# Two attention heads to a step: a hybrid decoder layer on one Trainium2 core

### Which function is being tuned?

```python
def forgetting_attention(q, k, v, f_logit):
    c = cumsum(log_sigmoid(f_logit), axis=1)
    ...
    s = einsum('bqhd,bkhd->bhqk', q_i, k) * scale
    s = s + c_i[..., None] - cT[:, :, None, :]
    s = where(pos_k[None, :] <= pos_q[:, None], s, -inf)
    p = softmax(s, axis=-1)
    return einsum('bhqk,bkhd->bqhd', p, v)

def block_sparse_attention(q, k, v):
    # blocks of 256 keys, top 3 of them; with 512 tokens there are two blocks
    ...
    p = softmax(concatenate([s_sel, s_own], axis=-1), axis=-1)
    ...

def mixer(x, ...):
    (fq, fk, fv, ff, gq, gk, gv, ga, gr, mq, mk, mv, gates) = split(x @ w_in, SPLIT_POINTS, axis=-1)
    y_fox, y_gla, y_moba = ...
    ys = stack([y_fox, y_gla, y_moba], axis=2)
    up = einsum('bsnc,ncd->bsnd', ys, w_branch)
    g = sigmoid(gates.reshape(B, S, N_BRANCH, D_MODEL))
    merged = sum(g * up, axis=2)
    return merged @ w_out
```

### What was edited?

Heads 2p and 2p+1 of a branch are taken together, for the same block of queries, so 16 steps take the place of 32. A step does the scores of both heads (banks 4 and 5), then the causal terms of both, the transposes of the pair before (banks 6 and 3, one for each head), two thirds of a gate tile, and last the products of the pair before with the values, in turns of the two heads, which write the lower and the upper 64 partitions of bank 7. Products of a pair now come in the same step as its transposes. The 12 gate tiles of the stage use banks 0 and 1 alone. The transposes of the GLA branch (`carry(3)`) come behind the first three fills instead of the first one. The four sigmoids over the gates come behind the last step instead of being spread over the last four.

```diff
--- before.py
+++ after.py
@@ -86,15 +86,28 @@
          ("tok", 10), ("carry", 2)] + [("tok", n) for n in range(11, 16)]
 POOL_MIX = ()
 UNITS = 2 * HEADS * TT
-A_STEPS = UNITS + 2
+PAIRS = UNITS // 2
+FILLS = [range(0, 3), range(3, 6)] + [range(2 * n + 2, 2 * n + 4) for n in range(2, PAIRS + 1)]
+GATES_IN = 12
 LATE = [("up", 0), ("up", 1)]
 for q in range(3):
     LATE += [("gate", 12 + 4 * q + i) for i in range(4)] + [("up", 2 * q + 2), ("up", 2 * q + 3)]
 
 
 def unit(u):
-    branch, h, qt = u // (HEADS * TT), (u // TT) % HEADS, u % TT
-    return branch, h, qt
+
+    branch, pair, qt = u // (HEADS * TT), (u // (2 * TT)) % 2, u % (2 * TT) // 2
+    return branch, 2 * pair + u % 2, qt
+
+
+def tile_bank(mt):
+
+    return (mt - GATE) % 2 if GATE <= mt < GATE + GATES_IN else mt % 4
+
+
+def gates_after(step):
+
+    return [f // 3 for f in FILLS[step] if f % 3 == 2]
 
 
...
@@ -583,13 +595,15 @@
                 c, j = chunk_of(mt)
                 if ks[0] == 0:
                     weights(c)
-                    if mt >= 4:
-                        pe.wait_ge(proj_read, mt - 3)
+                    if GATE <= mt < GATE + GATES_IN:
+                        pe.wait_ge(proj_read, mt - 1)
+                    elif mt >= 4:
+                        pe.wait_ge(proj_read, max(mt - 3, GATE + GATES_IN) if mt > GATE + GATES_IN else mt - 3)
                 for k in ks:
                     if mt == SMALL:
                         pe.wait_ge(x_lo, k // 2 + 1)
                     o = (j * KT + k) * P
-                    last = split3(bank[mt % 4][:, :], w_hi[c % 2][:, o:o + P], w_lo[c % 2][:, o:o + P],
+                    last = split3(bank[tile_bank(mt)][:, :], w_hi[c % 2][:, o:o + P], w_lo[c % 2][:, o:o + P],
                                   xT_hi[:, k, :], xT_lo[:, k, :], k == 0, k == KT - 1)
                 if ks[-1] == KT - 1:
                     last.then_inc(used if j == 1 or mt == SMALL else first_tile, 1)
@@ -674,44 +688,56 @@
             pe.wait_ge(crow_in, 16 * HEADS)
             pe.wait_ge(pool_ready, 2)
             pe.wait_ge(y_scaled, 1)
-            for s in range(FILL_STEPS):
-                if s == 1:
-                    carry(3)
-                if s < UNITS:
-                    branch, h, qt = unit(s)
-                    if s >= 2:
-                        pe.wait_ge(exp_done, s - 1)
-                    n = (qt + 1) * P
+            def scores(n):
+
+                if n:
+                    pe.wait_ge(exp_done, 2 * n)
+                k_cols = (unit(2 * n)[2] + 1) * P
+                for u in (2 * n, 2 * n + 1):
+                    branch, h, qt = unit(u)
                     a = h % 2 * DH
                     q, k = (f_q[0:DH + 1, h, :], f_k[0:DH + 1, h, :]) if branch == 0 else (
                         m_q[a:a + DH, h // 2, :], m_k[a:a + DH, h // 2, :])
-                    pe.matmul(bank[4 + s % 2][:, 0:n], q[:, qt * P:(qt + 1) * P], k[:, 0:n], start=True, stop=True)
-                    pe.matmul(bank[4 + s % 2][:, qt * P:n], ident_b, causal, start=False, stop=True,
+                    pe.matmul(bank[4 + u % 2][:, 0:k_cols], q[:, qt * P:(qt + 1) * P], k[:, 0:k_cols], start=True, stop=True)
+                for i in range(2):
+                    pe.matmul(bank[4 + i][:, k_cols - P:k_cols], ident_b, causal, start=False, stop=True,
                               skip_group_check=True).then_inc(score_done, 1)
-                if s == 1:
-                    columns(*fill(s))
-                    pe.wait_ge(yT_lo_ready, 2)
-                if 1 <= s <= UNITS:
-                    u = s - 1
+
+            def probs_transposes(n):
+                for u in (2 * n, 2 * n + 1):
                     pe.wait_ge(norm_done, u + 1)
-                    pe.wait_ge(pT_read, u)
                     for kt in range(unit(u)[2] + 1):
-                        last = transpose(bank[6][:, kt * P:(kt + 1) * P], probs[u % 2][:, kt * P:(kt + 1) * P])
+                        last = transpose(bank[(6, 3)[u % 2]][:, kt * P:(kt + 1) * P], probs[u % 2][:, kt * P:(kt + 1) * P])
                     last.then_inc(pT_done, 1)
-                if s != 1:
-                    columns(*fill(s))
-                if 2 <= s < UNITS + 2:
-                    u = s - 2
-                    branch, h, qt = unit(u)
-                    pe.wait_ge(pT_read, u + 1)
-                    if u % 8 == 0 and u:
-                        pe.wait_ge(yT_lo_ready, 2 + u // 8)
-                    col = 512 * branch + DH * h
-                    a = h % 2 * DH
-                    for kt in range(qt + 1):
+
+            def products(n):
+                pe.wait_ge(pT_read, 2 * n + 2)
+                if n % TT == 0 and n:
+                    pe.wait_ge(yT_lo_ready, 2 + n // TT)
+                qt = unit(2 * n)[2]
+                for kt in range(qt + 1):
+                    for u in (2 * n, 2 * n + 1):
+                        branch, h, qt = unit(u)
+                        col = 512 * branch + DH * h
+                        a = h % 2 * DH
                         last = pe.matmul(bank[7][a:a + DH, qt * P:(qt + 1) * P], values[:, kt, col:col + DH],
                                          probsT[u % 2][:, kt * P:(kt + 1) * P], start=kt == 0, stop=kt == qt)
-                    last.then_inc(pv_done, 1)
+                last.then_inc(pv_done, 1)
+
+            for s in range(PAIRS + 1):
+                if s < PAIRS:
+                    scores(s)
+                if s >= 2:
+                    probs_transposes(s - 1)
+                for f in FILLS[s]:
+                    columns(*fill(f))
+                if s == 0:
+                    carry(3)
+                if s == 1:
+                    pe.wait_ge(yT_lo_ready, 2)
+                    probs_transposes(0)
+                if s >= 1:
+                    products(s - 1)
 
 
             for kind, n in LATE:
@@ -993,7 +1019,7 @@
                 act_e.wait_ge(*tile_done(mt))
                 if mt == TOK_A:
                     act_e.wait_ge(pool_ready, 1)
-                b = bank[mt % 4]
+                b = bank[tile_bank(mt)]
                 if mt == SMALL:
                     A(ga_sb[:, :], b[0:16, :], ACT.Copy)
                     ins = A(f_raw[:, :], b[32:32 + HEADS, :], ACT.Copy)
@@ -1078,35 +1104,35 @@
                 act_e.wait_ge(proj_read, GATE + 3 * d + 3)
                 A(gates[:, 3 * d:3 * d + 3, :], gates[:, 3 * d:3 * d + 3, :], ACT.Sigmoid).then_inc(gate_sig, 1)
 
-            for s in range(FILL_STEPS + 1):
+            for s in range(PAIRS + 2):
                 if s == 1:
                     act_e.wait_ge(carry_pe, 4)
                     for i in range(2):
                         A(yT_hi[:, 2 + i, :], bank[6 + i][:, :], ACT.Copy).then_inc(yT_hi_ready, 1)
-                if s < UNITS:
-                    act_e.wait_ge(max_ready, s + 1)
+                if s < PAIRS:
+                    if s:
+                        act_e.wait_ge(pT_done, 2 * s)
+                    n = (unit(2 * s)[2] + 1) * P
+                    for i in range(2):
+                        act_e.wait_ge(max_ready, 2 * s + i + 1)
+                        A(probs[i][:, 0:n], bank[4 + i][:, 0:n], ACT.Exp, bias=row_max[:, i:i + 1],
+                          accum_out=row_sum[:, i:i + 1]).then_inc(exp_done, 1)
+                if 1 <= s <= PAIRS:
                     if s >= 2:
-                        act_e.wait_ge(pT_done, s - 1)
-                    n = (unit(s)[2] + 1) * P
-                    A(probs[s % 2][:, 0:n], bank[4 + s % 2][:, 0:n], ACT.Exp, bias=row_max[:, s % 2:s % 2 + 1],
-                      accum_out=row_sum[:, s % 2:s % 2 + 1]).then_inc(exp_done, 1)
-                if 1 <= s <= UNITS:
-                    u = s - 1
-                    act_e.wait_ge(pT_done, u + 1)
-                    if u >= 2:
-                        act_e.wait_ge(pv_done, u - 1)
-                    n = (unit(u)[2] + 1) * P
-                    A(probsT[u % 2][:, 0:n], bank[6][:, 0:n], ACT.Copy).then_inc(pT_read, 1)
-                if s >= 10 and (s - 10) % 8 == 0:
-                    pair = (s - 10) // 8
-                    act_e.wait_ge(pv_done, 8 * pair + 8)
+                        act_e.wait_ge(pv_done, s - 1)
+                    n = (unit(2 * s - 2)[2] + 1) * P
+                    for i in range(2):
+                        act_e.wait_ge(pT_done, 2 * s - 1 + i)
+                        A(probsT[i][:, 0:n], bank[(6, 3)[i]][:, 0:n], ACT.Copy).then_inc(pT_read, 1)
+                if s >= 5 and (s - 5) % TT == 0:
+                    pair = (s - 5) // TT
+                    act_e.wait_ge(pv_done, TT * pair + TT)
                     A(yT_hi[:, (0, 1, 4, 5)[pair], :], bank[7][:, :], ACT.Copy).then_inc(yT_hi_ready, 1)
-                if s >= 3 and s % 3 == 0:
-                    g = s // 3 - 1
+                for g in gates_after(s - 1) if s else ():
                     copy_out(GATE + g)
                     after("gate", g)
-                if s > UNITS:
```

(41 more changed lines are left out.)

### What did one profiled run look like?

The page is one execution under the profiler, slowest core; times in us unless marked ns, Lnnn a source line. Parts: engine busy times, 40 slices in busy tenths (PEclk is TensorE's granted clock), DMA queues, the critical chain, the costliest instruction groups (busy, mean ns, idle before and its releaser), DMA issues.

```text
span 1627.4 us, 22373 instructions
## 1 busy us (share of the span) xinstructions
PE 1565.8 (96%) x7488; PEld 1252.0 (77%) x7488; DVE 1332.8 (82%) x1150; ACT 1027.7 (63%) x895; POOL 400.0 (25%) x310
## 2 busy tenths in 40 slices
PE   7899999999969999999999999999999999999996
PEld 5677666887858888888888888888888788888883
DVE  4653333546569999999999999999999999999996
ACT  4433434332247777777777777777777777777771
POOL 3000000000004422224432223442222443222330
PEclk9999999999979999999999999999999999999999
DMA  8122011225369999999999999999999999999953
GB/s 304 56 76 78 27 52 52 104 102 201 164 257 386 393 405 392 391 391 368 387 366 387 384 387 380 372 372 380 384 383 383 375 377 375 385 382 385 379 178 130
DMA packets 76400, 477.04 MB, mean 293 GB/s; under 512 B 12744, under 2 KB 14232, under 8 KB 23320
## 3 DMA queue, kind: packets, MB, share of 16 engines
q1 hardware_dynamic: 66136, 451.81, 70.7%
q0 software_dynamic: 10224, 24.68, 6.4%
HBM read 463.78 MB, written 23.67 MB: 300 GB/s over the span
## 4 chain that ended last, share of the span: by engine, by line
PE 89%; DVE 6%; ACT 3%; issue 1%; DMA 1%; SPq 0%; ACTq 0%; POOL 0%; POOLq 0%; DVEq 0%
PE bank L821 15%; PE bank L823 14%; PE bank L825 14%; PE bank L835 7%; PE bank L838 7%; PE bank L836 7%; PE bank L570 5%; PE bank L572 5%; PE bank L571 5%; PE bank L575 4%; PE bank L712 1%; PE bank L688 1%; ACT w_hi L985 1%; PE bank L810 1%; DVE scoreT L1311 1%
## 5 line engine op out<-in xcount | busy, mean ns | idle before, releaser
L1425 DVE TENSOR_TENSOR w_lo<-raw,w_hi 128x2048 fp32r<-128x2048 f32 x384 | 865.7, 2286 | 42.4 <-ACT w_hi L1123 41.1
L1123 ACT ACTIVATE w_hi<-raw 128x2048 fp32r<-128x2048 f32 x384 | 731.6, 1914 | 109.8 <-PE bank L825 103.7
L821 PE MATMUL bank<-w_hi,xe_hi 128*128 128x512 f32 x1024 | 412.5, 403 | 1.8 <-DVE w_lo L1425 1.8
L823 PE MATMUL bank<-w_lo,xe_hi 128*128 128x512 f32 x1024 | 400.3, 391 | 0.0
L825 PE MATMUL bank<-w_hi,xe_lo 128*128 128x512 f32 x1024 | 316.5, 390 | 0.0
L821 PEld LDWEIGHTS bank<-w_hi,xe_hi 128*128 128x128 f32 x1024 | 192.8, 188 | 52.4 <-issue 16.1
L1693 POOL COPY six_now<-row_ix 128x1 int32 (+1 forms) x31 | 64.3, 2075 | 661.1 <-ACT y_sb L1161 661.1
L825 PEld LDWEIGHTS bank<-w_hi,xe_lo 128*128 128x128 f32 x1024 | 192.5, 188 | 41.9
L823 PEld LDWEIGHTS bank<-w_lo,xe_hi 128*128 128x128 f32 x1024 | 193.1, 189 | 36.2
L835 PE MATMUL bank<-w_hi,aT_hi 128*128 128x512 f32 x512 | 199.3, 389 | 1.5 <-DVE aT_lo L1491 1.5
L836 PE MATMUL bank<-w_lo,aT_hi 128*128 128x512 f32 x512 | 199.2, 389 | 0.0
(11 more groups left out here) (225 smaller groups left out, 1825.1 us busy)
## 6 DMA issues: line engine op xcount, KB each, us to landing
raw<-in_wexp SPq DMA_DIRECT2D x384, 1024.0 KB, 8.0
raw<-in_wmix SPq DMA_DIRECT2D x29, 1024.0 KB, 4.8
bias_row<-bias_scratch SPq DMA_DIRECT2D x192, 3.0 KB
xT_in<-in_xT SPq DMA_DIRECT2D x4, 512.0 KB, 7.2
x<-in_x SPq DMA_DIRECT2D x1, 2048.0 KB, 7.7
x_scratch<-x SPq DMA_DIRECT2D x4, 512.0 KB, 5.8
end_x<-acc_scratch SPq DMA_DIRECT2D x4, 512.0 KB, 5.0
out<-ln_t SPq DMA_DIRECT2D x4, 512.0 KB, 2.6
```

Of the source, the lines that this page charges most:

```text
L821: pe.matmul(banks[b][:, :], xe_hi[:, k, :], w_hi[s][:, cols[b]], start=half == 1 and k == 0, stop=False)
L823: pe.matmul(banks[b][:, :], xe_hi[:, k, :], w_lo[s][:, cols[b]], start=False, stop=False)
L1123: A(w_hi[j % 4][:, :], raw[j][:, :], ACT.Copy).then_inc(first.hi, 1)
L1425: TTO(w_lo[j % 4][:, :], raw[j][:, :], w_hi[j % 4][:, :].bitcast(F32), ALU.subtract)\
```

### What were the times without the change?

| | |
|---|---|
| time, median of 3 runs | 1630.62 us (1627.91 to 1630.88) |
| time of the profiled execution | 1629.21 us |
| its span | 1627.4 us |
| TensorE matmul busy | 1565.8 us (96%) |
| VectorE busy | 1332.8 us (82%) |
| ScalarE busy | 1027.7 us (63%) |
| TensorE in the chain that ended last | 89% |
| stage of the change | from 145.25 us (first scores) to 280.7 us (last product) |
| TensorE, VectorE, ScalarE busy in 144 to 284 us | 130.47, 51.50, 57.49 us of 140 |

### What was expected?

The prediction took TensorE to bound the stage; waits 5.5, MoBA scores 5, products 4 and fewer changes of kind 2 sum to 16.5 us saved, giving 1614 us, range 1604 to 1625.

### What happened to the run time?

Change in run time: -1.7%.

The changed kernel took 1601.61 us (1600.89 to 1602.94), the kernel before 1630.61 us beside it: a ratio of 0.9829 (95% interval 0.9817 to 0.9841), 29.0 us faster.

What follows compares the result with a forecast made beforehand.

Steps and rivals of the forecast that it cites:

- MoBA scores: In the attention stage, two heads' scores in rows 0 to 63 and 64 to 127 overlap: half of 11 us, 5 us, goes.
- That TensorE bounds the stage: In the attention stage TensorE is busy nearly all the time; the other engines' softmax chain fits beside it.
- Products: Products with the values, 22 us, heads alternating over array columns: overlap at one chance in two for up to 10 us, counted 4.
- Waits: TensorE's named waits in the stage, 9.6 us: 5.5 us come back, mostly from fills put ahead of the GLA transposes.
- The way to a slower kernel that it feared: Pair's softmax work leaves TensorE idle 1.5 us in each of 16 steps, 24 us against about 16 saved: 1638 us; slower 0.04.
- Gate tiles and changes of kind of work: On TensorE in the stage: 288 gate matmuls stay at 0.23 us, 66 us; fewer changes between kinds of work save about 2.

### Why was the prediction right in direction and too small?

The kernel got 29.0 us faster (1630.61 to 1601.61 us), where 16.5 us were forecast (1614 us, range 1604 to 1625). The main cause: about half of what the stage lost is work of two heads that runs on TensorE at the same time, in different columns or rows of its array. With the products of both heads made to use the same columns again (the second head's result is then not read) the kernel took 1609.55 us, 7.9 us more. With the scores of the two heads kept apart by a causal term it took 1609.00 us, 7.4 us more, of which 5.8 us are the MoBA scores' lost overlap. In TensorE's own time the overlap is 8.6 us of products and 5.9 us of scores, 14.5 of the 30.1 us that the attention stage lost. The forecast had 16.5 us for the stage; the 13.6 us that it missed are, by the stage's own times, some 4.6 of the products' overlap, 3 of the clock, 3 of fewer changes of kind, 1.1 of waits, 0.9 of MoBA scores and 1 that is not placed.

**That TensorE bounds the stage: right.** The stage fell from 138.9 to 108.8 us, and the experts' first activation copy came 30.3 us earlier.

**Products, the step that failed.** The forecast saw that the two heads would use columns 0 to 63 and 64 to 127, gave overlap one chance in two, and counted 4 us for up to 10. So the mechanism was named, as a coin toss, and the term was mis-sized. In the run the overlap came in full: products fell by 10.8 us, from 22.0 to 11.3. With both heads in the same columns, still in turns, a block of 16 product instructions took 1.89 us, in different columns 1.03 us; the rival reason, that neighbours no longer add into the same piece of PSUM, would have left it at 1.03. Of the 10.8 us, 8.6 are overlap and 2.2 the 0.15 us that each block of products costs, paid 16 times instead of 32. With the 10 us counted in full the forecast would have been 1608 us, still over 6 us above the time. The Trainium skill, TensorE: Matmul & The Clock Gate, Part 3 (Packing small matmuls), says that matmuls at different tile positions of the array, rows or columns, run concurrently; these numbers agree.

**MoBA scores: right.** Forecast 5 us, measured 5.9 (11.8 to 5.9 us). A pair of heads in rows 0 to 63 and 64 to 127 takes exactly as long as one did, 0.63 us for 256 keys. FoX heads share rows, and their scores fell by only 1.0 us.

**Waits: right, a little small.** Forecast 5.5 us back, measured 6.6 (9.5 us idle to 3.0). The forecast expected that a split of the weights would still catch a pair now and then; no step waited for its probabilities any more (3.4 us before). The way to a slower kernel that it feared, 1.5 us of new waiting in each of 16 steps, did not come true: the pair's maxima, exponentials and copies fit beside the transposes and gate matmuls, and only one step waited for its copies, 1.4 us.

**The clock, a term left out.** The forecast priced the wait for y_gla at its own 3.6 us. The trace of the kernel before shows more: after it TensorE ran for 7 us at a granted clock of 0.51, 1.2 GHz, and half of the 7 us was lost by that, about 3 us (an estimate from the stretch: eight gate matmuls at about 0.43 us instead of 0.23, the transposes of GLA at 1.8 us instead of 1.0, and a pair of score instructions at 0.85 instead of 0.54). With the GLA transposes put back to their old place the kernel took 1606.22 us, 4.6 us more, of which 3.3 are the wait and some 1.5 the clock, which was back at 1.00 sooner there. The wait is not the only way to it: in the kernel before, with two more fills ahead of the GLA transposes, the y_gla wait shrank to 0.2 us, the low clock came behind two shorter waits instead, and the time stayed (ratio 1.0002).

**Gate tiles and changes of kind of work: the second step that failed.** The forecast took the 288 gate matmuls as unchanged, at 0.23 us each and 66 us, and gave all changes of kind 2 us without working them out. The gate matmuls took 74.5 us before and 68.6 us after. One that comes first after transposes holds TensorE for 0.31 to 0.32 us instead of 0.23, and one that is followed by products for 0.31 to 0.33. There are 35 groups of fills in the kernel before and 17 after, so some 18 x (0.09 + 0.08) = 3 us (an estimate) of the 5.9 us that the gate tiles saved; another 1.8 are the eight slow ones of the clock, and about 1 us is not placed. With the products' 2.2 us and the FoX scores' 1.0, less the 1.2 us that transposes got dearer, it makes some 5 us. Why a change costs is not shown, and it is not one rule for all of them: from transposes to gate matmuls the form stays 128*128 and costs 0.08 us, from gate matmuls to transposes it stays too and costs nothing ahead of the probabilities (0.23 us, at the one such place in the kernel after) and 0.07 us ahead of GLA's. The Trainium skill, TensorEngine Tiling (Array Packing), Key Properties, says that a change of tiling mode drains TensorE. Of these borders only the one from gate matmuls (128*128) to products (128*64) is such a change; the trace agrees that it costs, 0.09 us, which is less than the 0.39 us that the profile gives a gate matmul from start to end.

**The range.** It ended at 1604 us, 2.4 us above the time. It had room for the full products and 4 us more, while the clock and the changes of kind, both readable in the trace of the kernel before, were worth 3 us each beyond the forecast.

The parts add: with the same columns, the causal term between and the old place of the GLA transposes all at once the kernel took 1622.43 us, 20.8 us above the changed one, where one by one they cost 7.9, 7.4 and 4.6 us, 19.9 together. What then remains of the gain, 9.7 us of the stage, goes with the pairing itself, half as many blocks and 3.3 us less of idle time, and some 1.4 us of it with a low clock that lasted for a shorter time. Not told apart in that remainder are the two banks for gate tiles and the later sigmoids; no wait in the trace after names either.

### What carries over to other kernels?

Where two small products use different rows or different columns of the array, put them close together in TensorE's order and count one of them as free: look for a row like 16 instructions in the time of 8. Put no work that uses the whole array between them. Price a wait of TensorE of some microseconds together with the granted clock of the stretch behind it. And before taking such a wait away, ask whether TensorE has work right after it: moving two fills ahead of the wait gained nothing (ratio 1.0002) in a kernel whose next step was then left without a fill.

### What did the runs show of the hardware?

- Products that use different columns overlap without being neighbours: done head by head, blocks of 8, 12 and 16 instructions took 0.59, 1.07 and 1.51 us, in turns 0.59, 0.81 and 1.03, in the same columns 1.02, 1.45 and 1.89. About four instructions of the second head run beside the first.
- Two heads' scores in rows 0 to 63 and 64 to 127, 256 keys each, take 0.63 us together as neighbours. With one causal term (128*128, bf16) between them each takes its own 0.63 us.
- Two heads that write partitions 0 to 63 and 64 to 127 of one PSUM bank, in turns, overlap fully: 0.055 us an instruction for 0.109.
- After the same kind of wait of 3.3 to 3.6 us, the low clock lasted 7 us in one kernel and about half of that in another; shorter waits of 1.5 and 0.5 us close together were followed by a low clock as well (a mean of 0.60 from 158 to 165 us).
- A gate matmul (128*128, 512 columns) holds TensorE for 0.23 us before another gate matmul and, at the one such place, before transposes of probabilities (0.30 us before those of GLA), and for 0.31 to 0.33 us before products (128*64) or as the first one after transposes.
